# State space stage: TensorE takes a tile's backward chunk inputs ahead of that tile's blocks within the chunks

### Which function is being tuned?

```python
ug = u.reshape(bsz, l, N_SSM_GROUPS, SSM_GROUP)          # 32 groups of 16 channels, 64 complex states each
y = d_skip * ug
for direction, rev in ((0, False), (1, True)):
    bu = jnp.einsum('blgc,gpc->blgp', ug, b_bar[direction])
    a = jnp.broadcast_to(lam_bar[direction][None, None], bu.shape)
    _, states = lax.associative_scan(_scan_op, (a, bu), reverse=rev, axis=1)
    y = y + jnp.real(jnp.einsum('gcp,blgp->blgc', cmat[direction], states))
```

### Which lines change?

In TensorE's program `chunk_inputs(c, 1)` moves ahead of `within(c)`, for tile 0 and for tiles 1 to 3. The programs of the other engines are the same; so are the instructions of TensorE, but for their order.

```diff
         turned_weights(0)
         chunk_inputs(0, 0)
+        chunk_inputs(0, 1)
         within(0)
-        chunk_inputs(0, 1)
         for c in range(4):
             if c < 3:
                 turned_weights(c + 1)
                 chunk_inputs(c + 1, 0)
             outputs(c)
             if c < 3:
+                chunk_inputs(c + 1, 1)
                 within(c + 1)
-                chunk_inputs(c + 1, 1)
```

### What did one profiled run look like?

How to read it: one execution, slowest core, us unless ns; L and a number is a source line. 1 busy time by engine, 2 the same in 40 slices (tenths; PEclk the granted TensorE clock), 3 DMA queues, 4 the chain that set the end, 5 groups by cost and what they waited for, 6 DMA issues and landing times.

```text
span 1224.1 us, 18599 instructions; the slowest of 8 cores (1213.4 to 1224.1 us)
## 1 busy us (share of the span) xinstructions
PE 907.3 (74%) x5934; PEld 524.6 (43%) x5977; DVE 821.6 (67%) x1330; ACT 567.2 (46%) x991; POOL 195.0 (16%) x208
## 2 busy tenths in 40 slices
PE   0223888823485665686777767999999999799997
PEld 0112445413364554355333333555555555344443
DVE  4246677489999995042677765999999999423323
ACT  3214655553544531233576754666666666211111
POOL 0000001010000010200000002444444543200000
PEclk9976999865565655576898998999999999899999
DMA  5612344670060554501243425334333342223333
GB/s 146 205 27 73 122 137 136 189 121 1 10 125 29 81 101 143 153 1 52 70 138 104 135 90 70 52 52 61 52 53 52 53 61 36 69 69 104 103 126 115
DMA packets 70767, 107.68 MB, mean 88 GB/s; under 512 B 9904, under 2 KB 50096, under 8 KB 70672
## 3 DMA queue, kind: packets, MB, share of 16 engines
q1 hardware_dynamic: 40016, 75.15, 21.9%
q0 software_dynamic: 30656, 31.34, 13.9%
HBM read 95.84 MB, written 29.50 MB: 102 GB/s over the span
## 4 chain that ended last, share of the span: by engine, by line
PE 53%; DVE 20%; issue 11%; ACT 9%; DMA 6%; SPq 1%; DVEq 0%; ACTq 0%; POOL 0%; POOLq 0%
PE wide L650 22%; PE wide L662 12%; PE wide L504 4%; DVE mm L684 4%; DVE cv L690 3%; PE wide L366 3%; DVE mm L930 3%; PE wide L582 2%; ACT PT L1117 2%; PE wide L602 2%; DMA angb<-pos 2%; DVE x1t L690 2%; PE wide L381 2%; PE wide L572 1%; ACT h2b L1117 1%
## 5 line engine op out<-in xcount | busy, mean ns | idle before, releaser
L650 PE MATMUL wide<-h2T,wub 128*128 128x412 bf16 (+1 forms) x1760 | 310.2, 339 | 7.7 <-DMA wub<-w_up 7.7
L690 DVE SCALAR_TENSOR_TENSOR cv<-wide,cw,cv 128x410 f32<-128x410 f32 (+1 forms) x440 | 282.4, 645 | 38.9 <-ACT cv L1117 14.7
L650 PEld LDWEIGHTS wide<-h2T,wub 128*128 128x128 bf16 x1760 | 171.1, 97 | 146.6 <-issue 10.5
L1117 ACT ACTIVATE cv<-wide,cb,cw 128x410 f32<-128x410 f32 (+1 forms) x220 | 152.4, 693 | 117.2 <-PE wide L650 117.1
L1473 POOL TENSOR_TENSOR actT<-cv,cv 128x410 bf16<-128x410 f32 (+1 forms) x110 | 116.3, 1057 | 174.9 <-ACT cv L1117 155.7
L662 PE MATMUL wide<-wdn,actT 128*128 128x512 bf16 x564 | 132.0, 386 | 4.6 <-POOL actT L1473 4.1
L684 DVE TENSOR_TENSOR x<-wide,x1r 128x512 f32<-128x512 f32 x32 | 21.9, 691 | 109.3 <-DMA x1r<-x_scr 71.1
L662 PEld LDWEIGHTS wide<-wdn,actT 128*128 128x128 bf16 x576 | 57.1, 99 | 74.5 <-issue 8.7
L366 PE MATMUL wide<-hT,w_in_bf 128*128 128x512 bf16 x248 | 59.0, 398 | 10.6 <-DVE hT L800 9.0
L353 PE MATMUL psb<-ident,hb 128*128 128x128 bf16 x256 | 19.3, 230 | 60.2 <-DVE hb L690 31.8
L504 PE MATMUL wide<-Pr,Wc 64*128 64x136 bf16 x512 | 63.8, 316 | 0.0
(11 more groups left out here) (163 smaller groups left out, 1445.2 us busy)
## 6 DMA issues: line engine op xcount, KB each, us to landing
xt<-x SPq DMA_DIRECT2D x32, 512.0 KB, 6.2
wub<-w_up POOLq DMA_DIRECT2D x22, 512.0 KB, 8.7
xc<-x SPq DMA_DIRECT2D x17, 512.0 KB, 3.9
x_scr<-x1t POOLq DMA_DIRECT2D x17, 512.0 KB, 4.7
x1r<-x_scr SPq DMA_DIRECT2D x16, 512.0 KB, 4.1
y<-yo SPq DMA_DIRECT2D x16, 512.0 KB, 2.9
wst<-w_in SPq DMA_DIRECT2D x8, 640.0 KB, 5.9
wdn<-w_down POOLq DMA_DIRECT2D x18, 256.0 KB, 6.5
```

Source lines behind the costliest of these rows:

```text
L650: ins = pe.matmul(pf[:, 0:n + 2], wub[(p // 2) % 2 * 2 + gv][:, k, p % 2 * 128:p % 2 * 128 + 128], h2T[:, k, 1 + t0:3 + t0 + n], start=(k ...
L690: v.scalar_tensor_tensor(out=out, in0=a, scalar=s, in1=b, op0=op0, op1=op1).then_inc(dve_done, dve_up(*key))
L1117: a.activation(out=out, in_=in_, func=func, **how).then_inc(act_done, act_up(*key))
```

### How fast was the old version?

| | |
|---|---|
| time, median of 3 runs | 1227.68 us (1224.34 to 1229.02) |
| profiled execution: its own time | 1225.66 us |
| profiled execution: span of the slowest core | 1224.1 us |
| spans of the 8 cores | 1213.4 to 1224.1 us |
| granted TensorE clock, mean | 0.842 to 0.849 |
| busy over the span: PE, DVE, ACT, POOL | 74%, 67%, 46%, 16% |
| 320 to 340 us: PE, DVE, ACT busy of 20 us; granted clock | 11.45, 19.79, 7.03; 0.50 |
| 412 to 435 us: PE, DVE, ACT busy of 23 us; granted clock | 7.46, 22.89, 14.29; 0.65 |
| 458 to 483 us: PE, DVE, ACT busy of 25 us; granted clock | 11.53, 16.62, 4.38; 0.57 |

### What was expected?

VectorE was taken to set the pace where the change acts. Tile 0's late table +11.9, tile 3's hole -7.8 and late outputs +4.1 gave +8.2 us on 1227.7, so 1235.9 us, range 1230 to 1240.

### What happened to the run time?

Change in run time: +0.52%.

| | before | after |
|---|---|---|
| time, median of 20 runs | 1227.57 us | 1234.98 us |
| ratio, 95% interval | | 1.0052 (1.0037 to 1.0067) |
| profiled execution: its own time, span of the slowest core | 1225.66, 1224.1 us | 1239.25, 1237.7 us |
| state space stage on VectorE, mean of the 8 cores | 209.6 us | 216.4 us |

The change costs 0.52%, about 6.4 us, by the ratio. The medians, 7.4 us apart, are over all 20 runs of each kernel; the ratio leaves out four runs, one of before and three of after, that took over 4% longer than the rest. The profiled execution of after is the slowest that entered the ratio, so its whole span overstates the loss. The last line of the table does not suffer from that: it runs from the start of VectorE's first `mm<-ncraw,PW` to the end of its last write of `Pr`, and grew by 6.8 us.

A forecast was written before the change was run, and what follows sets the result against it.

The forecast's parts named there:

- Its likeliest case, slower by over 0.5%: Whole kernel: over 0.5% slower than before, chance 0.72; within 0.5% had 0.24, faster by over 0.5% had 0.04.
- VectorE sets the pace and its one large hole, 7.8 us before tile 3's backward scan, goes.: Tile 3: VectorE's 7.80 us wait for backward chunk inputs disappears when TensorE makes them before the blocks.
- Tile 0: 11.9 us lost to the late table.: Tile 0: late blocks' evictions delay ScalarE's backward table to near 322.9; VectorE's scan, begun at 311.03 before, loses 11.9 us.
- TensorE used to build tile 0's blocks in its 14 us of waiting before the backward inputs.: Tile 0 before the change: TensorE built blocks during 14 us of waiting before 304.61; now they follow 304.61 + 3.6.
- Tiles 1 and 2: the blocks' delay is absorbed by ScalarE's idle time but for about 4 us, hidden in tile 1 and paid in tile 2.: Tiles 1 and 2: blocks about 13.4 us later, idle ScalarE absorbs 9.6; late GELUs and outputs cost 4.1 us in tile 2.
- The sum.: Whole kernel: +11.9 - 7.8 + 4.1 = +8.2 us.
- The time shifts everything behind it.: Behind the stage: last outputs, gates and all that follows shift by the same 8.2 us, giving 1235.9 us.

### Why was the prediction right?

The prediction was 8.2 us slower, 1235.9 us; measured were 6.4 us by the ratio, and 1234.98 us. Its likeliest case, slower by over 0.5%, came in narrowly: the loss is 0.52%, with an interval of 0.37 to 0.67%. The main cause of the slower time is tile 0. With TensorE's backward chunk inputs first, its blocks within the chunks start about 30 us later, since the inputs' PSUM banks are read by VectorE only at 305 us. ScalarE has the evictions of the blocks ahead of the backward table in its program, so the table comes late too, and VectorE, which sets the pace of the stage, waits 10.67 us for it. With the change in tile 0 alone the kernel took 1237.08 us, against 1228.07 us before. With the full change but the table moved ahead of the evictions it took 1222.01 us, and the wait was gone. The gain elsewhere did not make up for this: with tiles 1 to 3 alone changed the kernel took 1222.38 us.

- *VectorE sets the pace and its one large hole, 7.8 us before tile 3's backward scan, goes.* Right. The hole is absent after the change, and also where tile 3 alone was changed (1221.56 us).
- *Tile 0: 11.9 us lost to the late table.* The mechanism was right, the size 1.2 us too large. From the end of the chunk inputs to the end of the last eviction of the blocks it counted 10.2 us (308.2 to 318.4), by the pace of tile 1. It took 8.8 us (308.66 to 317.50); the table took 4.4 us as counted, and VectorE started 0.2 us behind it. Tile 1's own stretch after the change took 9.5 us (372.72 to 382.18), so about half of the difference was counted too long, and the rest goes with a higher granted clock. The windows of after (309 to 316 us) and of before (340 to 358 us), granted clock third from the end:

```profile
309.00:316.00 7.00, 6.47 (x101) 5.55 (x100) 2.34 (x4) 2.90 (x6) 0.00 (x0) 0.74 0.01 2
```

```profile
340.00:358.00 18.00, 16.59 (x179) 13.62 (x177) 17.69 (x19) 5.93 (x13) 0.00 (x0) 0.50 0.68 134
```

- *TensorE used to build tile 0's blocks in its 14 us of waiting before the backward inputs.* Misread, without effect on the sum. TensorE's timeline of before has the last block matmul at 290.24, and the 14.06 us of waiting begin behind it: there was time for the blocks and the wait both.
- *Tiles 1 and 2: the blocks' delay is absorbed by ScalarE's idle time but for about 4 us, hidden in tile 1 and paid in tile 2.* Right: the wait for tile 2's outputs grew from 0.85 to 5.71 us, 4.9 instead of 4.1 us. The prediction's own terms, 13.4 us of delay less 9.6 us of idle time, give 3.8, not 4.1 us. The sum had no wait of ScalarE for GpSimd's subtraction, which is there in tiles 1 and 2 (1.24 us in tile 1), and which brings the 3.8 near the 4.9. With tile 3 alone changed the wait stayed at 0.86 us.
- *Left out: GpSimd's effect on VectorE.* The subtraction of tile 1's forward turns slowed VectorE by 1.14 us before and by nothing after, because it moved onto instructions with an operand in PSUM. The Trainium skill, page "SBUF — State Buffer", section "SBUF: two separate sides", says that GpSimd and VectorE exclude each other on a shared pair of ports when a VectorE instruction has two inputs in SBUF and the GpSimd instruction reads SBUF. The trace agrees in kind: 3.49 against 2.35 us with both inputs in SBUF, 2.34 us unchanged with one in PSUM.
- *The sum.* 8.2 - 1.2 - 1.1 + 0.8 = 6.7 us, by the terms as measured; the stage grew by 6.6 us on the cores whose rows are shown and by 6.8 us in the mean. That the time came so near the forecast is partly luck: the errors have both signs.
- *The time shifts everything behind it.* Right for this change. It is not exact: with tile 3 alone changed the stage was 7.6 us shorter and the time 6.4 us (4.5 to 8.1), with tiles 1 to 3 changed 2.7 and 5.0 us (3.2 to 6.8). With tile 3 alone changed the gates behind the stage took 1.7 us more in its profile (48.4 against 46.7 us, means of the cores).

### What carries over to other kernels?

An instruction moved in one engine's program is also moved in the programs of all engines that consume its results in order. So before moving a wait forward, follow what stands behind the delayed work in the consumer's program: here a table that had nothing to do with the blocks. A gain found in one iteration (7.8 us in the last tile) is to be taken there alone, or with the consumer's order changed too; here the first and the last iteration have other slack than the rest.

### What did the runs show of the hardware?

In the traces of before and after, a GpSimd subtraction of 128 x 1024 f32, shown as 2.7 to 2.9 us, lengthens the VectorE work beside it by about 2.1 us when that has both inputs in SBUF. It did so on each kind of instruction that it met there, as VectorE's timeline of after shows for tiles 0 and 1: a write of `Pr` that takes 0.69 us elsewhere takes 2.80 us, and a pair that takes 2.35 us takes 4.50 us.

```profile
333.50 2.80 DVE L684 TENSOR_TENSOR Pr<-mm,cosC 128x544 bf16<-128x544 f32 x1
...
395.33 4.50 DVE L684 TENSOR_TENSOR Wc<-mm,mm 128x1024 bf16<-128x1024 f32 x2
```

The gates behind the stage, the same instructions on every core, took 45.0 to 45.4, 47.3 to 47.9 or 50.3 to 50.7 us from the first to the last. The level goes with the three stretches of 32 matmuls between them that sum squares. In the six profiles, 48 cores in all, the cores at the lowest level have no such stretch of 7.0 us, those at the middle level have one, and those at the highest two; the others took 4.8 to 5.7 us. With tiles 1 to 3 alone changed, core 1 (47.7 us) shows:

```profile
527.04 6.96 PE L582 MATMUL wide<-onec,sqs 128*128 128x1 f32 x32 [3.07 <-ACT sqs L1117]
...
541.86 5.39 PE L582 MATMUL wide<-onec,sqs 128*128 128x1 f32 x32 [2.97 <-ACT sqs L1117]
...
555.31 5.21 PE L582 MATMUL wide<-onec,sqs 128*128 128x1 f32 x32 [2.97 <-ACT sqs L1117]
```

The granted clock in these three stretches was 0.50, 0.66 and 0.69. A difference of about 2.6 us between two profiles can so come from one stretch at the lower clock and the gates next to it, and is no evidence on a change by itself.
